# Down projections with eight sets of seven block products per column pair, evenly spaced, and the first column group's eviction four steps later

## The chip, the cores and the metric

The kernel runs on one core of a Trainium2 chip. The time is device microseconds (us) of one execution, the median of several. The engines are called by the profile's names: PE (TensorE, matrix products), DVE (VectorE), ACT (ScalarE), POOL (GpSimd) and SP (SyncE, which here only issues loads).

## What is computed

One decoder layer over 256 rows of width 2048: two feed-forward networks (FFN) of hidden width 5504 with an attention part between them. The change touches only the last product of each FFN, `@ w_out`, which both FFNs run:

```python
def swiglu(h, w_in, w_out):
    gu = h @ w_in
    g, u = jnp.split(gu, 2, axis=-1)
    return (jax.nn.silu(g) * u) @ w_out

x = x + 0.5 * rmsnorm(swiglu(h, ffn1_w_in[l], ffn1_w_out[l]), ffn1_norm_post[l])
```

`silu(g) * u` is called a below: 256 rows by 5504, that is two row tiles by 43 hidden tiles of 128. `w_out` is 5504 by 2048, four column groups of 512.

## The kernel before

**Arithmetic.** Every fp32 factor is split in a high part, rounded by a copy, and a low part, the rest. A block product (128x128 by 128x512) is three matmuls: high by high, high by low, low by high (`block`, lines 750 to 752). The weights come from memory unsplit, so that every block of them is loaded by SP into `raw` (a ring of four places), rounded by ACT to `w_hi` (`down_split` on ACT, line 1098), and its rest is subtracted by DVE to `w_lo` (`down_split` on DVE, line 1683). `w_hi` and `w_lo` are rings of four.

**Places and steps.** A down stage runs over two column pairs, called passes here: pass one makes columns 0 to 1023, pass two the rest. A pass is a list of places (`DOWN_SLOTS`), and each place is two steps. The engines count in steps: `multiplied` counts those that PE has finished, `hi_ready` and `lo_ready` those that ACT and DVE have prepared. ACT and DVE work three steps ahead of PE (`LEAD` is 3): their loop index p prepares step p + 3. ACT may write step s only when PE has finished step s - 4, since the ring has four buffers (`place_wait`). Two kinds of place:

- An ordinary place loads four hidden tiles of one column group (1 MB). Each of its steps has two weight blocks, and four block products (two row tiles each). The last place of a column group, (0, 10) or (1, 10), has three hidden tiles: its second step has one block and two products.
- A set takes two places, `SET_RAW` and `SET_SUMS`, four steps. It multiplies two hidden tiles by both column groups with seven block products instead of eight, by sums and differences of blocks of both factors. It loads four weight blocks (1 MB, two transfers, L511 and L514). DVE makes four sums of them (L1674 to L1676, the "block sums") ahead of its split of the set's first step; ACT can round the set's second step only when they are there (`set_sums`). The four steps have 2, 2, 2 and 1 weight blocks and 2, 2, 2 and 1 products.

The sums on the side of a are made once per FFN for each group of two sets: `make_sets` has DVE join high and low parts (`join`, L1549), make four sums (`sums`, L1556 to L1559, the "group sums"), then ACT rounds them (`round_sets`, L1147) and DVE takes the rest (`rest`, L1563). Groups 0 and 1 are made while the stage before still runs. Group 2 is made inside pass one, by hooks at loop indices 14, 15 and 18 of DVE and 16 of ACT.

**Order.** Nothing schedules at run time: each engine's order is the program's. A hook at index p runs before that engine's part of step p + 3. In pass one of `down_sets` DVE also has `rest_of_a` at index 13 (L1570). After the last set the four partial results in `tp` are folded into `y` (`partials`: ACT L1203, then DVE L1697 and L1698, then L1701 and L1702). `both(n, done)` adds the accumulator of a column group to `y` (L1708, "eviction") and so frees it.

**The end of pass two.** PE goes over the last steps once for row tile 0 and then again for row tile 1, eight steps in the first FFN and four in the second (`skew`). In the first FFN the last four steps' weights are put in a ring of their own (`side_hi`, `side_lo`), so that steps up to the last can be prepared without waiting for PE.

Of the kernel before, what the change touches and what calls it, by code (L numbers as in the profile page):

```python
# [27 lines left out]
P = 128  # L28
# [15 lines left out]
PAIRS = D_FF // CW  # L44
# [6 lines left out]
FAST = 2  # L51
# [39 lines left out]
    return len(FAST_PAIRS) * k + len([f for f in FAST_PAIRS if f < i])  # L91


DOWN_GROUPS = 3
DOWN_SETS = 2 * DOWN_GROUPS
SET_RAW, SET_SUMS = range(4, 6)

# [1 line left out]
def down_slots():  # L99

    s = iter(range(DOWN_SETS))

    def both():
        n = next(s)
        return [(SET_RAW, n), (SET_SUMS, n)]

    def std(*parts):
        return [(STD, (par, 4 * i, min(4, FT - 4 * i))) for par, i in parts]
    return (std((0, 3), (0, 4), (1, 3)) + both() + std((0, 5)) + both() + std((1, 4), (0, 6)) + both() + std((1, 5))
            + both() + std((0, 7), (1, 6)) + both() + std((0, 8)) + both()  # L110
            + std((0, 9), (0, 10), (1, 7), (1, 10), (1, 8), (1, 9)))


DOWN_SLOTS = down_slots()
# [127 lines left out]
def layer_kernel(nc, x, ffn1_norm_pre, ffn1_w_in, ffn1_w_out, ffn1_norm_post, mix_norm_pre, w_in,  # L242
                 diff_lambda, diff_subln, swa_sinks, w_branch_diff, w_branch_swa, w_out,
                 mix_norm_post, ffn2_norm_pre, ffn2_w_in, ffn2_w_out, ffn2_norm_post, out):
    with ExitStack() as ctx:
# [9 lines left out]
        def sb(name, shape, dt, at):  # L255
# [40 lines left out]
                  for m in range(MT)]  # L296
        assert 4 * FAST * P + (MT + 1) * CW <= FT * SEQ - spare
        places = [(r_x, r_x + 16 * FAST * P), (r_x + 32 * FAST * P, r_x + 48 * FAST * P),
                  (r_h + 4 * HALF, r_h + 4 * HALF + 16 * FAST * P)]
        assert len(places) == DOWN_GROUPS  # L300
        set_hi = [sb(f"set_hi{g}", [P, 4, 2, P], F32R, hi) for g, (hi, _) in enumerate(places)]
        set_raw = [sb(f"set_raw{g}", [P, 4, 2, P], F32, lo) for g, (_, lo) in enumerate(places)]
# [350 lines left out]
        def _(pe):  # L653
# [161 lines left out]
            def down_sets(b8, f, uses, turn_first=None):  # L815
# [20 lines left out]
                def ready(t, p):  # L836

                    kind, arg, half = DOWN_SUBS[p]
                    if p == 0:
                        pe.wait_ge(acc_free[0], 2 * (uses[0] + t))  # L840
                    if p == 2 * DOWN_SLOTS.index((STD, (1, 12, 4))):
                        pe.wait_ge(acc_free[1], 2 * (uses[1] + t))
                    if kind == STD and t == 0 and half == 0:
                        pe.wait_ge(a_ready, 2 * ((PAIRS + 1) * f + arg[1] // 4 + 1))
                    if kind == SET_RAW and half == 0:
                        if t == 0:
                            pe.wait_ge(set_ready, DOWN_GROUPS * f + arg // 2 + 1)
                        if arg == 0 and 2 * f + t > 0:
                            pe.wait_ge(partial_out, 2 * f + t)
# [187 lines left out]
        def _(act):  # L1037
# [158 lines left out]
            def down_sets(b8, f, uses, g_d, after):  # L1196
                k = 2 * f
                act.wait_ge(multiplied, 8 * b8)
                act.dma_start(gain[:], g_d[0:1, :].partition_broadcast(P)).then_inc(gain_in, 16)

                def copy_first(t):
                    act.wait_ge(multiplied, 8 * b8 + t * DOWN_LEN + SHARED_END)
                    nc.scalar.activation(y[0][:, 2 * t * CW:(2 * t + 1) * CW], tp[:, 0, :], ACT.Copy)\  # L1203
                        .then_inc(first_copied, 1)

                def square_y(n, m):
                    act.wait_ge(acc_free[n % 2], 2 * (uses[n % 2] + n // 2) + m + 1)
                    square(Q_Y[k] + 2 * n + m, y[m][:, n * CW:(n + 1) * CW], ssq[:, m, n:n + 1])

                end, last = FIRST_END, 2 * DOWN_LEN - SKEW  # L1210
                hooks = {12: lambda: round_a(f, PAIRS), 16: lambda: round_sets(f, DOWN_GROUPS - 1),
                         SHARED_END: lambda: copy_first(0), end + 1: lambda: (square_y(0, 0), square_y(0, 1)),
                         DOWN_LEN + 1: lambda: (square_y(1, 0), square_y(1, 1)),
                         DOWN_LEN + SHARED_END: lambda: copy_first(1),
                         last + 1: lambda: (square_y(2, 0), square_y(2, 1), square_y(3, 0))}
                if after is not None:
                    hooks[2 * DOWN_LEN - 1] = lambda: piece_parts(after)(0, 1)
                for p in range(2 * DOWN_LEN):
                    if p in hooks:
                        hooks[p]()  # L1220
                    down_split(b8, f, p)
                square_y(3, 1)
# [172 lines left out]
        def _(dve):  # L1395
# [143 lines left out]
            def make_sets(f, g):  # L1539

                def join():
                    dve.wait_ge(a_ready, 2 * ((PAIRS + 1) * f + g + 1))
                    if g < DOWN_GROUPS - 1:
                        dve.wait_ge(stage_ready, 2 * fast_count(f, PAIRS))
                        if f:
                            dve.wait_ge(x_saved, 16)
# [139 lines left out]
            def down_sets(b8, f, uses, factor):  # L1686
# [24 lines left out]
                def both(n, done):  # L1711
                    dve.wait_ge(multiplied, 8 * b8 + done)
                    add(n, 0)
                    add(n, 1)
# [13 lines left out]
                def first_row():  # L1728
# [3 lines left out]
                    add(3, 0)  # L1732
                    post_var(0)
                    scale_y(3, 0)
                sets = make_sets(f, DOWN_GROUPS - 1)

                def join():
                    dve.wait_ge(multiplied, 8 * b8)
                    sets[1]()
                end, n8 = FIRST_END, DOWN_LEN  # L1740
                (a0, b0), (a1, b1) = partials(0), partials(1)
                hooks = {13: lambda: rest_of_a(f, PAIRS), 14: join, 15: sets[2], 18: sets[4],
                         SHARED_END + 1: a0, SHARED_END + 2: b0, end: lambda: both(0, end),
                         end + 2: lambda: (scale_y(0, 0), scale_y(0, 1)),
                         n8: lambda: both(1, n8), n8 + 2: lambda: (scale_y(1, 0), scale_y(1, 1)),
                         n8 + SHARED_END + 1: a1, n8 + SHARED_END + 2: b1, 2 * n8 - SKEW: lambda: both(2, n8 + end)}
                update = residual(k)
# [280 lines left out]
```

## Time and profile before

| | us |
|---|---|
| median of 3 runs | 2002.24 (2002.20 to 2002.56) |
| the profiled execution, its own time | 2002.54 |
| its span in the trace | 2000.7 |
| PE busy | 1978.9 |
| DVE busy | 1471.9 |
| ACT busy | 1069.5 |
| down stage of the first FFN, in the trace | about 478 to 708 |
| down stage of the second FFN | about 1767 to 1990 |

PE is busy nearly all the time, so the number of matmuls and the gaps between them make the time. DVE and ACT only matter where PE comes to a step that they have not prepared. Times in the trace are starts, in us from the start of the span; a row's second number is its duration, which on every engine overlaps the next instruction's start somewhat, so that costs are better read from start to start.

### The profile page before, as it was taken

Reading aid. Unit: us, or ns where it says so; the run is one execution under the profiler, and the core shown is the slowest. Engines: PE = TensorE matmul, PEld = TensorE weight load, DVE = VectorE, ACT = ScalarE, POOL = GpSimd, SP = SyncE. Lnnn points to the kernel's source line nnn. Section 1 sums busy time; section 2 is a strip of 40 time slices with the busy share of each in tenths; the row PEclk is TensorE's granted clock in tenths of the full one; section 3 lists DMA queues with packets and bytes.
Section 4 is the critical chain, followed back from the end, with each engine's and each line's share of the span. In section 5 each row is a group of like instructions: output and inputs, shape, how many; then the busy total and the mean of one; then the engine's idle time right before and its main releaser. Section 6 shows DMA issues by size and latency. Waiting matters only on the chain.

```text
span 2000.7 us, 23352 instructions
## 1 busy us (share of the span) xinstructions
PE 1978.9 (99%) x9034; PEld 1642.1 (82%) x9034; DVE 1471.9 (74%) x1704; ACT 1069.5 (53%) x1384; POOL 104.8 (5%) x179
## 2 busy tenths in 40 slices
PE   8999999999999999999999999999999999999997
PEld 6888888889888878888888888888888888888886
DVE  6888888767877765556655665588888887678676
ACT  6555555545555554445655554465555554555453
POOL 0000000000000001110100000000100001000000
PEclk9999999999999999999999999999999999999999
DMA  6777777757566767864544556567777777666564
GB/s 235 239 237 236 238 238 235 259 186 242 198 212 214 246 189 235 248 211 149 163 152 148 169 189 210 189 211 241 226 249 226 235 242 248 203 224 211 183 247 141
DMA packets 206365, 427.90 MB, mean 214 GB/s; under 512 B 9985, under 2 KB 18482, under 8 KB 205106
## 3 DMA queue, kind: packets, MB, share of 16 engines
q1 hardware_dynamic: 195794, 388.16, 58.9%
q0 software_dynamic: 10000, 35.14, 6.0%
q10 hardware_dynamic: 464, 3.15, 0.4%
q8 instruction: 70, 1.15, 0.2%
q14 instruction: 37, 0.30, 0.1%
HBM read 407.80 MB, written 18.61 MB: 213 GB/s over the span
## 4 chain that ended last, share of the span: by engine, by line
PE 94%; DVE 3%; ACT 2%; issue 1%; DMA 0%; POOL 0%; DVEq 0%; POOLq 0%; ACTq 0%
PE acc L750 17%; PE acc L752 17%; PE acc L751 17%; PE acc L677 9%; PE acc L679 9%; PE acc L678 9%; PE tp L750 4%; PE tp L752 4%; PE tp L751 4%; PE tp L963 1%; PE tp L704 1%; PE tp L937 1%; ACT junk L1132 1%; ACT w_hi L1053 1%; PE tp L947 1%
## 5 line engine op out<-in xcount | busy, mean ns | idle before, releaser
L1074 ACT ACTIVATE w_hi<-raw 128x1024 fp32r<-128x1024 f32 (+1 forms) x400 | 404.1, 1023 | 314.7 <-PE acc L752 212.1
L1445 DVE TENSOR_TENSOR w_lo<-raw,w_hi 128x1024 fp32r<-128x1024 f32 (+1 forms) x400 | 465.2, 1178 | 137.4 <-ACT w_hi L1074 134.9
L1412 DVE TENSOR_TENSOR w_lo<-raw,w_hi 128x1024 fp32r<-128x1024 f32 x215 | 260.9, 1223 | 217.3 <-ACT w_hi L1053 217.1
L750 PE MATMUL acc<-w_hi,h_hi 128*128 128x512 f32 (+1 forms) x928 | 354.4, 382 | 0.6 <-DVE w_lo L1445 0.6
L751 PE MATMUL acc<-w_lo,h_hi 128*128 128x512 f32 (+1 forms) x928 | 354.1, 382 | 0.0
L752 PE MATMUL acc<-w_hi,h_lo 128*128 128x512 f32 (+1 forms) x928 | 354.0, 382 | 0.0
L1053 ACT ACTIVATE w_hi<-raw 128x1024 fp32r<-128x1024 f32 x215 | 224.5, 1055 | 195.6 <-PE acc L679 194.2
L1098 ACT ACTIVATE w_hi<-raw 128x1024 fp32r<-128x1024 f32 (+1 forms) x217 | 214.0, 996 | 196.4 <-PE acc L752 125.7
L1683 DVE TENSOR_TENSOR w_lo<-raw,w_hi 128x1024 fp32r<-128x1024 f32 (+1 forms) x217 | 244.7, 1144 | 89.6 <-ACT w_hi L1098 87.2
L677 PE MATMUL acc<-w_hi,h_hi 128*128 128x512 f32 x736 | 292.9, 398 | 5.3 <-DVE w_lo L1412 5.1
L679 PE MATMUL acc<-w_hi,h_lo 128*128 128x512 f32 x736 | 287.8, 391 | 0.0
L678 PE MATMUL acc<-w_lo,h_hi 128*128 128x512 f32 x736 | 287.3, 390 | 0.0
L750 PE MATMUL acc<-w_hi,a_hi 128*128 128x512 f32 x528 | 205.6, 389 | 0.4 <-DVE w_lo L1683 0.4
L751 PE MATMUL acc<-w_lo,a_hi 128*128 128x512 f32 x528 | 205.4, 389 | 0.0
L752 PE MATMUL acc<-w_hi,a_lo 128*128 128x512 f32 x528 | 205.4, 389 | 0.0
L750 PEld LDWEIGHTS acc<-w_hi,h_hi 128*128 128x128 f32 x928 | 174.2, 188 | 33.3 <-DVE w_lo L1445 1.8
L752 PEld LDWEIGHTS acc<-w_hi,h_lo 128*128 128x128 f32 x928 | 174.2, 188 | 31.4
L751 PEld LDWEIGHTS acc<-w_lo,h_hi 128*128 128x128 f32 x928 | 174.2, 188 | 31.0
L677 PEld LDWEIGHTS acc<-w_hi,h_hi 128*128 128x128 f32 x736 | 138.8, 189 | 33.9 <-issue 4.5
L679 PEld LDWEIGHTS acc<-w_hi,h_lo 128*128 128x128 f32 x736 | 138.7, 188 | 29.8
L678 PEld LDWEIGHTS acc<-w_lo,h_hi 128*128 128x128 f32 x736 | 139.0, 189 | 27.4
L750 PEld LDWEIGHTS acc<-w_hi,a_hi 128*128 128x128 f32 x528 | 99.1, 188 | 21.6 <-DVE w_lo L1683 1.2
(210 smaller groups left out, 2368.3 us busy)
## 6 DMA issues: line engine op xcount, KB each, us to landing
raw<-in_ffn_w_in SPq DMA_DIRECT2D x126, 1024.0 KB, 5.1
raw<-in_w_in SPq DMA_DIRECT2D x68, 1024.0 KB, 5.3
raw<-in_ffn_w_out SPq DMA_DIRECT2D x56, 1024.0 KB, 5.2
raw<-in_ffn_w_in SPq DMA_DIRECT2D x68, 512.0 KB, 4.4
raw<-in_ffn_w_out SPq DMA_DIRECT2D x48, 512.0 KB, 5.1
raw<-in_w_out SPq DMA_DIRECT2D x16, 1024.0 KB, 5.1
bounce<-blocks POOLq DMA_DIRECT2D x26, 512.0 KB, 3.7
blocks<-bounce POOLq DMA_DIRECT2D x104, 128.0 KB, 3.8
```

What stands on the lines that cost most here:

```text
L677: nc.tensor.matmul(o, xh, wh, start=first, stop=False)
L678: nc.tensor.matmul(o, xh, wl, start=False, stop=False)
L679: mm = nc.tensor.matmul(o, xl, wh, start=False, stop=last)
L750: nc.tensor.matmul(o[:, 0:width], x[0], wh, start=first, stop=False)
L751: nc.tensor.matmul(o[:, 0:width], x[0], wl, start=False, stop=False)
L752: return nc.tensor.matmul(o[:, 0:width], x[1], wh, start=False, stop=last)
L1053: nc.scalar.activation(hi, raw[:, g % 4, s % 2 * 2:s % 2 * 2 + 2], ACT.Copy).then_inc(hi_ready, 1)
L1074: nc.scalar.activation(w_hi[:, s % 4, 0:n], raw[:, g % 4, s % 2 * 2:s % 2 * 2 + n], ACT.Copy)\
L1098: nc.scalar.activation(w_parts(s)[0][:, 0:n], raw[:, g % 4, s % 2 * 2:s % 2 * 2 + n], ACT.Copy)\
L1412: nc.vector.tensor_tensor(lo, raw[:, g % 4, s % 2 * 2:s % 2 * 2 + 2], hi.bitcast(F32), ALU.subtract).then_inc(lo_ready, 1)
L1445: nc.vector.tensor_tensor(w_lo[:, s % 4, 0:n], raw[:, g % 4, s % 2 * 2:s % 2 * 2 + n], w_hi[:, s % 4, 0:n].bitcast(F32), ALU.subtract).the ...
L1683: nc.vector.tensor_tensor(lo[:, 0:n], raw[:, g % 4, s % 2 * 2:s % 2 * 2 + n], hi[:, 0:n].bitcast(F32), ALU.subtract).then_inc(lo_ready, 1)
```

## The change

There are eight sets per pass where there were six: hidden tiles 12 to 15, which were the ordinary places (0, 3) and (1, 3), become sets 6 and 7, with a fourth group for their sums of a. In the list of places exactly one ordinary place now stands between each two sets; before it was one or two. A pass has 14 ordinary places and 8 sets, 60 steps, where it had 16 and 6, 56 steps. The group made for sets 4 and 5 (group 2) has its rest one index later; group 3 is made by hooks at indices 26, 27 and 31. The eviction of the first column group and what follows it in pass one move four indices on.

```diff
-DOWN_GROUPS = 3
+DOWN_GROUPS = 4
...
-    return (std((0, 3), (0, 4), (1, 3)) + both() + std((0, 5)) + both() + std((1, 4), (0, 6)) + both() + std((1, 5))
-            + both() + std((0, 7), (1, 6)) + both() + std((0, 8)) + both()
-            + std((0, 9), (0, 10), (1, 7), (1, 10), (1, 8), (1, 9)))
+    return (std((0, 4), (0, 5), (1, 4)) + both() + std((1, 5)) + both() + std((0, 6)) + both() + std((1, 6))
+            + both() + std((0, 7)) + both() + std((0, 8)) + both() + std((0, 9)) + both() + std((0, 10)) + both()
+            + std((1, 7), (1, 10), (1, 8), (1, 9)))
...
-                  (r_h + 4 * HALF, r_h + 4 * HALF + 16 * FAST * P)]
+                  (r_h + 4 * HALF, r_h + 4 * HALF + 16 * FAST * P), (r_h + 2 * HALF, r_h + 10 * HALF)]
...
-                hooks = {12: lambda: round_a(f, PAIRS), 16: lambda: round_sets(f, DOWN_GROUPS - 1),
-                         SHARED_END: lambda: copy_first(0), end + 1: lambda: (square_y(0, 0), square_y(0, 1)),
+                hooks = {12: lambda: round_a(f, PAIRS), 17: lambda: round_sets(f, 2), 29: lambda: round_sets(f, 3),
+                         SHARED_END: lambda: copy_first(0), end + 5: lambda: (square_y(0, 0), square_y(0, 1)),
...
-                hooks = {13: lambda: rest_of_a(f, PAIRS), 14: join, 15: sets[2], 18: sets[4],
-                         SHARED_END + 1: a0, SHARED_END + 2: b0, end: lambda: both(0, end),
-                         end + 2: lambda: (scale_y(0, 0), scale_y(0, 1)),
+                hooks = {13: lambda: rest_of_a(f, PAIRS), 14: join, 15: sets[2], 19: sets[4], 26: more[1], 27: more[2], 31: more[4],
+                         SHARED_END + 1: a0, SHARED_END + 2: b0, end + 4: lambda: both(0, end),
+                         end + 6: lambda: (scale_y(0, 0), scale_y(0, 1)),
```

`FIRST_END` and `SHARED_END` are worked out from the list: before they are 48 and 44, after both are 52.

**First place: DVE in pass one of the first FFN, from the split of step 17 on.** Before:

```order
L1683 TENSOR_TENSOR w_lo<-raw,w_hi 128x1024
L1556 TENSOR_TENSOR set_raw_79<-joined_0_85,joined_1_86 128x256
L1557 TENSOR_TENSOR set_raw_79<-joined_1_86 128x256
L1558 TENSOR_TENSOR set_raw_79<-set_raw_79,joined_0_85 128x256
L1559 TENSOR_TENSOR set_raw_79<-joined_0_85,set_raw_79 128x256
L1683 TENSOR_TENSOR w_lo<-raw,w_hi 128x1024 x2
L1674 TENSOR_TENSOR raw<-raw 128x1024
L1675 TENSOR_TENSOR raw<-raw 128x512
L1676 TENSOR_TENSOR raw<-raw 128x512
L1683 TENSOR_TENSOR w_lo<-raw,w_hi 128x1024
L1563 TENSOR_TENSOR set_lo_82<-set_raw_79,set_hi_76 128x1024
```

After, from the same split:

```order
L1683 TENSOR_TENSOR w_lo<-raw,w_hi 128x1024
L1556 TENSOR_TENSOR set_raw_80<-joined_0_88,joined_1_89 128x256
L1557 TENSOR_TENSOR set_raw_80<-joined_1_89 128x256
L1558 TENSOR_TENSOR set_raw_80<-set_raw_80,joined_0_88 128x256
L1559 TENSOR_TENSOR set_raw_80<-joined_0_88,set_raw_80 128x256
L1674 TENSOR_TENSOR raw<-raw 128x1024
L1675 TENSOR_TENSOR raw<-raw 128x512
L1676 TENSOR_TENSOR raw<-raw 128x512
L1683 TENSOR_TENSOR w_lo<-raw,w_hi 128x1024 x3
L1683 TENSOR_TENSOR w_lo<-raw,w_hi 128x512
L1563 TENSOR_TENSOR set_lo_84<-set_raw_80,set_hi_76 128x1024
```

The two splits that stood between the group sums and the block sums of the next set are gone, since one ordinary place is. The same eleven rows come a second time in the changed kernel, twelve steps later, for group 3.

**Second place: DVE at the end of pass two of the first FFN, from the folding of the partial results on.** Before:

```order
L1697 TENSOR_TENSOR y_55<-y_54,tp 128x512
L1698 TENSOR_TENSOR y_54<-y_55,tp 128x512
L1683 TENSOR_TENSOR w_lo<-raw,w_hi 128x1024
L1701 TENSOR_TENSOR y_55<-y_55,tp 128x512
L1702 TENSOR_TENSOR y_55<-y_55,tp 128x512
L1683 TENSOR_TENSOR w_lo<-raw,w_hi 128x1024 x2
L1683 TENSOR_TENSOR w_lo<-raw,w_hi 128x512
L1683 TENSOR_TENSOR side_lo<-raw,side_hi_92 128x1024 x3
L1708 TENSOR_TENSOR y_54<-y_54,acc 128x512
L1708 TENSOR_TENSOR y_55<-y_55,acc 128x512
L1683 TENSOR_TENSOR side_lo<-raw,side_hi_92 128x1024
```

After:

```order
L1697 TENSOR_TENSOR y_55<-y_54,tp 128x512
L1698 TENSOR_TENSOR y_54<-y_55,tp 128x512
L1683 TENSOR_TENSOR side_lo<-raw,side_hi_95 128x1024
L1701 TENSOR_TENSOR y_55<-y_55,tp 128x512
L1702 TENSOR_TENSOR y_55<-y_55,tp 128x512
L1683 TENSOR_TENSOR side_lo<-raw,side_hi_95 128x1024 x2
L1708 TENSOR_TENSOR y_54<-y_54,acc 128x512
L1708 TENSOR_TENSOR y_55<-y_55,acc 128x512
L1683 TENSOR_TENSOR side_lo<-raw,side_hi_95 128x1024
```

The folding now falls within the last eight steps, among the splits of the last four (side_lo), and the eviction follows two splits later.

## Rows read from the trace of the kernel before

**Rows 1.** The page: busy PE, and the chain that ended last
```profile
PE 1978.9 (99%) x9034; PEld 1642.1 (82%) x9034; DVE 1471.9 (74%) x1704; ACT 1069.5 (53%) x1384; POOL 104.8 (5%) x179
PE 94%; DVE 3%; ACT 2%; issue 1%; DMA 0%; POOL 0%; DVEq 0%; POOLq 0%; ACTq 0%
```

**Rows 2.** Waits, 478 to 708 us: engine line <- releaser: total us, times, longest
```profile
DVE w_lo L1683 <- ACT w_hi L1098: 41.1, 41, 1.6
...
PE acc L750 <- DVE w_lo L1683: 0.2, 1, 0.2
```

**Rows 3.** Timeline of PE: start, duration, line, operation, idle before; at step 21
```profile
518.60 0.39 PE L752 MATMUL tp<-w_hi,a_lo 128*128 128x512 f32 x1
519.17 0.50 PE L750 MATMUL acc<-w_hi,a_hi 128*128 128x512 f32 x1 [0.18 <-DVE w_lo L1683]
519.51 0.40 PE L751 MATMUL acc<-w_lo,a_hi 128*128 128x512 f32 x1
```

**Rows 4.** Timeline of PE: the same step of the second FFN
```profile
1807.73 0.50 PE L750 MATMUL acc<-w_hi,a_hi 128*128 128x512 f32 x1 [0.18 <-DVE w_lo L1683]
```

**Rows 5.** Timeline of PE: the last set's last product, then the step behind
```profile
670.94 0.39 PE L750 MATMUL tp<-w_hi,set_hi 128*128 128x512 f32 x1
...
671.62 0.39 PE L750 MATMUL acc<-w_hi,a_hi 128*128 128x512 f32 x1
```

**Rows 6.** Timeline of PE: the start of step 18, pass one
```profile
512.03 0.39 PE L750 MATMUL acc<-w_hi,a_hi 128*128 128x512 f32 x1
```

**Rows 7.** Timeline of DVE: the splits of steps 17 to 22 and between
```profile
507.00 1.22 DVE L1683 TENSOR_TENSOR w_lo<-raw,w_hi 128x1024 fp32r<-128x1024 f32 x1
508.15 0.42 DVE L1556 TENSOR_TENSOR set_raw<-joined,joined 128x256 f32<-128x256 f32 x1
...
509.74 1.22 DVE L1683 TENSOR_TENSOR w_lo<-raw,w_hi 128x1024 fp32r<-128x1024 f32 x1
511.90 1.22 DVE L1683 TENSOR_TENSOR w_lo<-raw,w_hi 128x1024 fp32r<-128x1024 f32 x1 [0.94 <-ACT w_hi L1098]
513.04 1.22 DVE L1674 TENSOR_TENSOR raw<-raw 128x1024 f32<-128x1024 f32 x1
...
515.63 1.22 DVE L1683 TENSOR_TENSOR w_lo<-raw,w_hi 128x1024 fp32r<-128x1024 f32 x1
516.76 1.22 DVE L1563 TENSOR_TENSOR set_lo<-set_raw,set_hi 128x1024 fp32r<-128x1024 f32 x1
517.90 2.35 DVE L1683 TENSOR_TENSOR w_lo<-raw,w_hi 128x1024 fp32r<-128x1024 f32 x2
```

**Rows 8.** Timeline of ACT in the same stretch
```profile
509.85 1.06 ACT L1147 ACTIVATE set_hi<-set_raw 128x1024 fp32r<-128x1024 f32 x1 [2.62 <-DVE set_raw L1559]
510.82 1.99 ACT L1098 ACTIVATE w_hi<-raw 128x1024 fp32r<-128x1024 f32 x2
515.74 2.62 ACT L1098 ACTIVATE w_hi<-raw 128x1024 fp32r<-128x1024 f32 x3 [2.93 <-DVE raw L1676]
```

**Rows 9.** Timeline of DVE: pass two of the first FFN, behind the last set
```profile
669.57 2.53 DVE L1683 TENSOR_TENSOR w_lo<-raw,w_hi 128x1024 fp32r<-128x1024 f32 x2 [1.00 <-ACT w_hi L1098]
672.29 1.83 DVE L1683 TENSOR_TENSOR w_lo<-raw,w_hi 128x1024 fp32r<-128x1024 f32 x2 [0.19 <-ACT w_hi L1098]
674.04 0.68 DVE L1697 TENSOR_TENSOR y<-y,tp 128x512 f32<-128x512 f32 x1
...
676.91 0.68 DVE L1701 TENSOR_TENSOR y<-y,tp 128x512 f32<-128x512 f32 x1
...
678.35 1.23 DVE L1683 TENSOR_TENSOR w_lo<-raw,w_hi 128x1024 fp32r<-128x1024 f32 x1
...
686.37 1.28 DVE L1708 TENSOR_TENSOR y<-y,acc 128x512 f32<-128x512 f32 x2
687.57 1.22 DVE L1683 TENSOR_TENSOR side_lo<-raw,side_hi 128x1024 fp32r<-128x1024 f32 x1
```

**Rows 10.** Timeline of ACT there: rounding of a single weight block
```profile
672.64 0.62 ACT L1098 ACTIVATE w_hi<-raw 128x512 fp32r<-128x512 f32 x1
```

More of the change, by code:

```diff
@@ L840, in ready @@
                         pe.wait_ge(acc_free[0], 2 * (uses[0] + t))
-                    if p == 2 * DOWN_SLOTS.index((STD, (1, 12, 4))):
+                    if p == 2 * DOWN_SLOTS.index((STD, (1, 16, 4))):
                         pe.wait_ge(acc_free[1], 2 * (uses[1] + t))
@@ L1542, in join @@
                     dve.wait_ge(a_ready, 2 * ((PAIRS + 1) * f + g + 1))
-                    if g < DOWN_GROUPS - 1:
+                    if g < 2:
                         dve.wait_ge(stage_ready, 2 * fast_count(f, PAIRS))
@@ L1734, in first_row @@
                     scale_y(3, 0)
-                sets = make_sets(f, DOWN_GROUPS - 1)
+                sets, more = make_sets(f, 2), make_sets(f, 3)
                 def join():
```

## The prediction, made before the changed kernel was run

> **What bounds the kernel now.** I read the page first: PE is busy 99% of the span, and the chain that ended last is PE for 94% [rows 1]. A matmul removed is therefore worth its whole distance to the next one, and any gap that appears on PE is lost in full. Next the waits of one down stage: DVE waited for ACT 41 times (41.1 us), ACT in its turn for PE, and PE for DVE only once [rows 2]. So DVE and ACT are ahead of PE and held back by the ring of four buffers; what they have in hand is a lead that cannot grow. The change takes work from PE and gives work to DVE, and packs that work closer. So the third look is the timeline, where the lead is least.
>
> There it has already run out once per FFN. At step 21 of pass one a matmul starts 0.57 us behind the last instead of 0.23, and its follower 0.34 behind instead of 0.23: 0.45 us lost [rows 3]. The second FFN has the same gap [rows 4]. It falls where DVE has made the group sums of group 2, the block sums of a set and the rest of group 2 within a few steps [rows 7].
>
> **What the change takes away.** Two sets more per pass save two block products, in two passes and two FFNs: eight. Three matmuls, the last product of a set, take 671.62 - 670.94 = 0.68 us from start to start [rows 5]. Eight times 0.68 is 5.44 us off PE. All of it is on the path, since nothing else fills PE there.
>
> A page weighs against this price. The trace has one matmul with its weight load every 0.227 us [rows 5]. The Trainium skill ("TensorE: Matmul & The Clock Gate", section Back-to-back issue gap) gives about 131 ns as the sustained spacing at 512 columns, by which a product would be 0.39 us and the saving 3.1, so that the sum below would end 2.3 us later. The measured spacing decides.
>
> **What it adds to DVE.** From start to start DVE needs 1.14 us for a split of two weight blocks, about 0.61 for one block, 2.59 for the block sums of a set (513.04 to 515.63) and 1.59 for the group sums (508.15 to 509.74) [rows 7, 9]. One set and one ordinary place in turn cost DVE 2.59 + 3 x 1.14 + 0.61 + 2 x 1.14 = 8.9 us, and PE 7 + 8 products, 10.2 us. So the alternation alone is sustainable with 1.3 us in hand per turn, and I cost it at nothing in the second passes; PE is the cover. Loads are the same 1 MB per place or set, on nearly the same clock, and POOL's order does not change. SP issues one more transfer per added set, and nobody waits for that.
>
> **The stalls at group 2, step by step.** Up to the group sums nothing changes in DVE's order or in PE's steps, so the measured starts hold. Before: group sums at 508.15, split of step 18 at 509.74, PE at step 18 at 512.03 [rows 6, 7]. Afterwards step 18 is the first of a set, and its block sums come ahead of its split.
> - Step 18: 509.74 + 2.59 = 512.33 is the new start of its split. PE can start 1.27 after a split's start (517.90 to 519.17, [rows 3, 7]): 513.60, against 512.03. PE waits 1.57.
> - Step 20: ACT may round step 19 about 0.11 after the block sums (515.74 against 515.63, [rows 7, 8]): 512.44. It then rounds the group (0.97, from 509.85 to 510.82, [rows 8]), because that hook stands ahead of step 20, and is at step 20 at 512.44 + 1.94 = 514.38. DVE's split follows 1.08 later (510.82 to 511.90, [rows 7, 8]): 515.46, and PE can start at 516.73. PE would be there at 513.60 + 4 x 0.68 = 516.32. It waits 0.41.
> - Step 22: split of step 21 at 516.60, then 0.61, then the group's rest 1.14 (516.76 to 517.90, [rows 7]), split of step 22 at 518.35, PE at 519.62. PE would be there at 516.73 + 3 x 0.68 = 518.77. It waits 0.85.
>
> Together 2.83, and 0.12 for the slow first matmul behind a wait [rows 3]; behind the earlier waits of a chain that cost is absorbed by the next wait. That is 2.95 us.
>
> **Group 3** is new work in pass one: join, group sums, ACT's rounding, rest, with hooks at 26, 27 and 31 where group 2 has 14, 15 and 19, twelve steps later in a list that repeats every six. From step 22 to step 28 DVE gains 1.3 us per turn, which brings it back to where ACT waits for PE: a lead of 0.82 us at the first step behind a set (split at 669.57, done at 670.80, PE there at 671.62, [rows 5, 9]). Group 2 starts from the same position. So group 3 costs 2.95 once more. Four groups in two FFNs: 11.8 us. The old gap, 2 x 0.45 = 0.9, goes, since it is the same chain.
>
> **The end of pass two in the first FFN.** Here PE takes the last eight steps for row tile 0 alone, at 0.68 per weight block. Before, the folding of the partial results came ahead of these eight; now it comes among them, and the eviction of column group 2 two splits later. Take T for the start of the step behind the last set, 671.62 before [rows 5]; the shapes of the next four steps are the same. Folding starts at T + 2.42, since 674.04 is that [rows 9]. A pair of adds takes 1.44 (676.91 to 678.35), so the split of step 116 is at T + 3.86, and ready for PE at T + 5.13; ACT has its block by then, being done at T + 1.5 with the one before [rows 10]. PE, after seven weight blocks, arrives at T + 4.76 and waits 0.37. Split 1.14, second pair 1.44: the split of step 117 is at T + 6.44, PE can start at T + 7.71 and would be there at T + 6.49: 1.22. Step 118 is in time. Step 119 comes after two splits and the eviction (1.20, 686.37 to 687.57, [rows 9]): T + 9.92, ready at T + 11.19, PE there at T + 10.43: 0.76. With two slow first matmuls that makes 2.35 + 0.24 = 2.6 us. The second FFN keeps its last four steps for this, and there each of steps 112 to 115 takes PE its full 2.72 or 1.36: the folding stays covered, nothing is added.
>
> The eviction in pass one, four indices later, is hidden: DVE does it behind step 58's split, while PE has 5 us of prepared steps, and PE needs the bank only at step 60. Without that cover it would cost 1.2 per FFN.
>
> **The sum.** -5.44 + 11.8 + 2.6 - 0.9 = +8.0 us. Against the profiled execution, 2002.54, that gives 2010.6; it stands 0.3 above the median of the runs shown. From the median, 2002.24, I take **2010.2 us**, 0.4% slower. Where the unseen costs lie: the slow first matmul is 0.12 at each of the nine new waits of the first FFN and six of the second at most, or nothing, 0.5 us down and 0.9 up. A reading off by 0.15 us at each of the four groups' starts is 0.6. So the forecast's own range is 2008 to 2012.
>
> **Rivals.**
> *The lead covers it (faster).* If DVE's added work found 3 us in hand at step 18, nothing of it would reach PE, and 5.44 and 0.9 would be gained: 1995.9. It decides at step 18: the split must be done before 512.03. The lead there is 512.03 - 510.96 = 1.07 us now [rows 6, 7], 2.59 are put in front, and two splits of cover are taken away. The old gap at step 21 speaks against this too [rows 3]. Chance 0.05.
> *Only one group stalls (same).* If DVE had regained more than one full step before group 3, as behind two ordinary places, or ACT's rounding stood in nobody's way, one group of the two and the end would be spared in part: 5.9 less, and half of the end, 2003. The ring speaks against it: a lead that the ring caps at 0.82 behind a set is not made larger by more time [rows 5, 9]. Chance 0.08.
> *The alternation itself does not hold (slower still).* Seven turns per pass at 8.9 against 10.2 us leave 1.3. If the closer block sums delay ACT, or loads land later, so that a turn takes 10.4, each of 28 turns would add 0.2: 2016. For it speaks that ACT waits for the block sums in each set [rows 8]; against it, that some sets stand one ordinary place apart already, and PE waits for a split only once in the whole stage [rows 2]. Chance 0.10.
>
> **Numbers.** Forecast 0.77, rivals 0.05, 0.08 and 0.10. A measurement of this kernel can tell about 0.2%, 4.0 us, from no change: same is 1998.2 to 2006.2. Faster has the first rival, 0.05; same has the second and a little of the forecast's lower edge, 0.10; slower the rest, 0.85. The range for 8 in 10 takes the forecast's own and a part of either side: 2006.8 to 2013.
>
> **What would show it.** In the changed trace PE should wait for w_lo (line 1683) in the first passes at steps 18, 20, 22, 30, 32 and 34, longest at 18 and 30 with 1.6 us each, in both FFNs alike, and at 116, 117 and 119 only in the first FFN; second passes dense; PE busy less by 5.4 but the span longer by 8. DVE should have no idle time from step 17's split to the block sums of step 24 but some 0.9 us ahead of step 20's split, released by ACT. I am wrong if PE's waits in the down stages add up to less than 9 us, if the second passes have gaps, or if a product takes another time than 0.68 us.

## The result, and the profile after

The changed kernel takes 2010.51 us (median of 5 runs, 2010.23 to 2011.49) against 2002.49 for the kernel before (5 runs). The ratio is 1.0041, with a 95% interval of 1.003 to 1.0053: 0.4% slower, 8.0 us, where 2010.2 was predicted. The profiled execution has a span of 2009.2 us against 2000.7.

On the page PE is busy for 1.5 us less than before [rows 1] and the span is 8.5 us longer. Section 1, the kernel after:

```profile
PE 1977.4 (98%) x9010; PEld 1636.4 (81%) x9010; DVE 1511.2 (75%) x1758; ACT 1082.8 (54%) x1402; POOL 105.4 (5%) x179
```

The 24 matmuls are gone (9034 to 9010). DVE is busy 39.3 us more. Where the time went is in the waits of the first FFN's down stage (478 to 714 us; engine, line, what it waited for, total us, times, longest), the kernel after:

```profile
PE acc L750 <- DVE w_lo L1683: 4.3, 4, 1.5
PE acc L750 <- DVE side_lo L1683: 1.4, 3, 0.8
```

Before, PE waited there for DVE once, 0.2 us [rows 2]. Timeline of PE, the kernel after: the starts of steps 18, 20, 22, 30 and 34 of pass one, then of steps 116, 117 and 119.

```profile
513.51 0.47 PE L750 MATMUL acc<-w_hi,a_hi 128*128 128x512 f32 x1 [1.50 <-DVE w_lo L1683]
...
516.12 0.39 PE L752 MATMUL acc<-w_hi,set_lo 128*128 128x512 f32 x1
516.53 0.50 PE L750 MATMUL tp<-w_hi,set_hi 128*128 128x512 f32 x1
...
519.49 0.47 PE L750 MATMUL acc<-w_hi,a_hi 128*128 128x512 f32 x1 [0.63 <-DVE w_lo L1683]
...
536.88 0.47 PE L750 MATMUL acc<-w_hi,a_hi 128*128 128x512 f32 x1 [1.50 <-DVE w_lo L1683]
542.87 0.47 PE L750 MATMUL acc<-w_hi,a_hi 128*128 128x512 f32 x1 [0.62 <-DVE w_lo L1683]
688.85 0.50 PE L750 MATMUL acc<-side_hi,a_hi 128*128 128x512 f32 x1 [0.21 <-DVE side_lo L1683]
691.30 0.50 PE L750 MATMUL acc<-side_hi,a_hi 128*128 128x512 f32 x1 [0.78 <-DVE side_lo L1683]
694.77 0.50 PE L750 MATMUL acc<-side_hi,a_hi 128*128 128x512 f32 x1 [0.45 <-DVE side_lo L1683]
```

The bracket counts from the modelled end of the matmul before. The loss is read from start to start instead, less the usual 0.23: 1.67 at 513.51, 0.18 at 516.53, 0.79 at 519.49, the same at step 30 to 34, then 0.37, 0.94 and 0.61. The slow first matmul behind each, 0.31 or 0.34 us to its follower instead of 0.23, adds some 0.1. The second FFN repeats the first pass and has nothing at its end (timeline of PE, the kernel after):

```profile
1807.90 0.47 PE L750 MATMUL acc<-w_hi,a_hi 128*128 128x512 f32 x1 [1.50 <-DVE w_lo L1683]
1813.88 0.47 PE L750 MATMUL acc<-w_hi,a_hi 128*128 128x512 f32 x1 [0.61 <-DVE w_lo L1683]
```

How the chain runs at steps 17 to 24, where rows 7 and 8 are before, is seen on DVE (timeline, the kernel after):

```profile
507.96 0.41 DVE L1556 TENSOR_TENSOR set_raw<-joined,joined 128x256 f32<-128x256 f32 x1
...
509.55 1.22 DVE L1674 TENSOR_TENSOR raw<-raw 128x1024 f32<-128x1024 f32 x1
...
512.15 2.43 DVE L1683 TENSOR_TENSOR w_lo<-raw,w_hi 128x1024 fp32r<-128x1024 f32 x2
515.25 1.83 DVE L1683 TENSOR_TENSOR w_lo<-raw,w_hi 128x1024 fp32r<-128x1024 f32 x2 [0.67 <-ACT w_hi L1098]
516.99 1.22 DVE L1563 TENSOR_TENSOR set_lo<-set_raw,set_hi 128x1024 fp32r<-128x1024 f32 x1
518.13 2.35 DVE L1683 TENSOR_TENSOR w_lo<-raw,w_hi 128x1024 fp32r<-128x1024 f32 x2
```

and on ACT, the same stretch:

```profile
512.26 1.06 ACT L1098 ACTIVATE w_hi<-raw 128x1024 fp32r<-128x1024 f32 x1 [5.20 <-DVE raw L1676]
513.23 1.04 ACT L1147 ACTIVATE set_hi<-set_raw 128x1024 fp32r<-128x1024 f32 x1
514.17 3.46 ACT L1098 ACTIVATE w_hi<-raw 128x1024 fp32r<-128x1024 f32 x4
```

The group sums at 507.96 are followed at once by the block sums at 509.55, so that the split of step 18 starts at 512.15 and PE at 513.51. ACT, which had waited 5.20 us for the block sums, rounds step 19, then the group, then step 20 at 514.17. DVE waits for that 0.67 us (0.83 from start to start, where about 0.9 was forecast), with its own list of work overdue. The rest of the group at 516.99 delays step 22.

### The profile page after: what moved, and what is told of

The parts are those of the page before. It is cut to its first block, busy times and chain, and to the rows that moved or that the text cites. A ratio compares the mean times of both kernels' runs of the same rounds, so it can differ in the third digit from the quotient of the medians.

```text
span 2009.2 us, 23418 instructions
## 1 busy us (share of the span) xinstructions
PE 1977.4 (98%) x9010; PEld 1636.4 (81%) x9010; DVE 1511.2 (75%) x1758; ACT 1082.8 (54%) x1402; POOL 105.4 (5%) x179
## 3 DMA queue, kind: packets, MB, share of 16 engines
q8 instruction: 69, 1.13, 0.2%
## 4 chain that ended last, share of the span: by engine, by line
PE 58%; DVE 2%; ACT 1%; issue 1%; DMA 1%; POOL 0%; DVEq 0%; POOLq 0%; ACTq 0%
PE acc L677 8%; PE acc L679 8%; PE acc L678 8%; PE acc L750 8%; PE acc L752 8%; PE acc L751 8%; PE tp L752 2%; PE tp L750 2%; PE tp L751 2%; PE tp L963 1%; PE tp L937 1%; PE tp L947 1%; DMA blocks<-bounce 0%; DVE w_lo L1683 0%; PE tp L704 0%
## 5 line engine op out<-in xcount | busy, mean ns | idle before, releaser
L1074 ACT ACTIVATE w_hi<-raw 128x1024 fp32r<-128x1024 f32 (+1 forms) x400 | 404.0, 1023 | 314.7 <-PE acc L752 212.5
L1445 DVE TENSOR_TENSOR w_lo<-raw,w_hi 128x1024 fp32r<-128x1024 f32 (+1 forms) x400 | 464.9, 1177 | 137.5 <-ACT w_hi L1074 135.0
L1098 ACT ACTIVATE w_hi<-raw 128x1024 fp32r<-128x1024 f32 (+1 forms) x233 | 225.6, 984 | 195.7 <-DVE raw L1676 80.8
L1683 DVE TENSOR_TENSOR w_lo<-raw,w_hi 128x1024 fp32r<-128x1024 f32 (+1 forms) x233 | 257.7, 1130 | 57.5 <-ACT w_hi L1098 55.6
L750 PE MATMUL acc<-w_hi,a_hi 128*128 128x512 f32 x480 | 187.4, 390 | 8.5 <-DVE w_lo L1683 8.5
L752 PE MATMUL acc<-w_hi,a_lo 128*128 128x512 f32 x480 | 186.8, 389 | 0.0
L751 PE MATMUL acc<-w_lo,a_hi 128*128 128x512 f32 x480 | 186.8, 389 | 0.0
L750 PEld LDWEIGHTS acc<-w_hi,a_hi 128*128 128x128 f32 x480 | 90.1, 188 | 30.1 <-issue 11.6
```

The costliest lines, as they stand in the source:

```text
L750: nc.tensor.matmul(o[:, 0:width], x[0], wh, start=first, stop=False)
L751: nc.tensor.matmul(o[:, 0:width], x[0], wl, start=False, stop=False)
L752: return nc.tensor.matmul(o[:, 0:width], x[1], wh, start=False, stop=last)
L1074: nc.scalar.activation(w_hi[:, s % 4, 0:n], raw[:, g % 4, s % 2 * 2:s % 2 * 2 + n], ACT.Copy)\
L1098: nc.scalar.activation(w_parts(s)[0][:, 0:n], raw[:, g % 4, s % 2 * 2:s % 2 * 2 + n], ACT.Copy)\
L1445: nc.vector.tensor_tensor(w_lo[:, s % 4, 0:n], raw[:, g % 4, s % 2 * 2:s % 2 * 2 + n], w_hi[:, s % 4, 0:n].bitcast(F32), ALU.subtract).the ...
```

## The experiments

**The group work spread out (e1_spread).** The theory, called packing below: the waits come from where the parts of the group work stand, not from how much there is in a pass. The rival, called volume: a first pass of eight sets is too much for DVE and ACT wherever it stands.

```diff
-                hooks = {12: lambda: round_a(f, PAIRS), 17: lambda: round_sets(f, 2), 29: lambda: round_sets(f, 3),
+                hooks = {12: lambda: round_a(f, PAIRS), 18: lambda: round_sets(f, 2), 36: lambda: round_sets(f, 3),
...
-                hooks = {13: lambda: rest_of_a(f, PAIRS), 14: join, 15: sets[2], 19: sets[4], 26: more[1], 27: more[2], 31: more[4],
+                hooks = {13: lambda: rest_of_a(f, PAIRS), 4: join, 6: sets[2], 19: sets[4], 24: more[1], 31: more[2], 38: more[4],
```

> The changed kernel with its list of places as it is, and only the work for groups 2 and 3 moved: on DVE join, group sums and rest at indices 4, 6, 19 for group 2 and 24, 31, 38 for group 3, ACT's roundings at 18 and 36. The same instructions in all, none of the three parts next to another. Packing theory (the waits come from the group's parts standing beside the block sums, within one turn of a set and an ordinary place): each part alone fits in the 1.3 us that DVE has in hand per turn and the 0.8 us of lead, so all PE waits of the first passes go, 4 x 2.8 plus the slow first matmuls, 11.8 us; the end of pass two in the first FFN stays with 2.1 to 2.6. Time 1998.7. Volume theory (DVE and ACT have too much to do in a first pass of eight sets, wherever it stands): the waits move to other steps and keep most of their sum; time 2008 to 2010.

Measured: 1998.61 us (ratio 0.9982 to before, 0.9972 to 0.9991), 11.9 us less than the changed kernel, 11.8 expected. From the waits of this kernel, 478 to 708 us:

```profile
PE acc L750 <- DVE side_lo L1683: 1.5, 3, 0.8
```

There is no line of PE waiting for w_lo left in that stage, nor a gap of PE in the second FFN's; the three waits for side_lo at the end of pass two stand as they were. Packing holds, volume is out: the same instructions, elsewhere in the list, turn 0.4% slower into 0.2% faster.

**ACT's rounding one index later (e2_round).** Is ACT a link of the chain?

```diff
-                hooks = {12: lambda: round_a(f, PAIRS), 17: lambda: round_sets(f, 2), 29: lambda: round_sets(f, 3),
+                hooks = {12: lambda: round_a(f, PAIRS), 18: lambda: round_sets(f, 2), 30: lambda: round_sets(f, 3),
```

> The changed kernel with ACT's rounding of groups 2 and 3 one index later (18 and 30), nothing else. If ACT's rounding ahead of step 20 is a link of the chain, as the prediction says: the wait at steps 20 and 32 (0.2 to 0.4 us) goes, and the chain's end at 22 and 34 comes 0.6 us earlier, since DVE can split step 20 at 514.6 instead of 515.5; four groups, 2.4 us, time 2008.1. If DVE alone makes the chain: the sum of the waits stays, time 2010.5. The waits at steps 18 and 30 stay 1.6 under both.

Measured: 2007.92 us (1.0027, 1.0016 to 1.0038), 2.6 less than the changed kernel, 2.4 expected. Timeline of ACT and then of DVE in this kernel:

```profile
512.14 2.01 ACT L1098 ACTIVATE w_hi<-raw 128x1024 fp32r<-128x1024 f32 x2 [5.20 <-DVE raw L1676]
514.05 1.04 ACT L1147 ACTIVATE set_hi<-set_raw 128x1024 fp32r<-128x1024 f32 x1
```

```profile
512.02 4.32 DVE L1683 TENSOR_TENSOR w_lo<-raw,w_hi 128x1024 fp32r<-128x1024 f32 x4
516.25 1.22 DVE L1563 TENSOR_TENSOR set_lo<-set_raw,set_hi 128x1024 fp32r<-128x1024 f32 x1
```

DVE now makes four splits without a gap and has the rest of the group at 516.25 instead of 516.99. The first waits are unchanged (1.67 at step 18), those at 20 and 32 are gone, those at 22 and 34 are 0.49 instead of 0.79. So the place of one instruction of 1 us, which comes four times (two groups in two FFNs), on an engine that is busy 54% of the time, cost 2.6 us.

**Group 3 left out (e4_nogroup3).** Sets 6 and 7 multiply by the parts of group 2. The lines shown are PE's choice of parts and DVE's hooks; ACT's rounding at 29 goes too, and the semaphore counts are those of three groups.

```diff
-                    g = s // 2
+                    g = min(s // 2, 2)
...
-                hooks = {13: lambda: rest_of_a(f, PAIRS), 14: join, 15: sets[2], 19: sets[4], 26: more[1], 27: more[2], 31: more[4],
+                hooks = {13: lambda: rest_of_a(f, PAIRS), 14: join, 15: sets[2], 19: sets[4],
```

> The changed kernel without the work for group 3 (join, sums, rounding, rest): sets 6 and 7 multiply by the parts of group 2, so that the result is another. All else, the 56 block products of the sets per pass among it, stays. Packing theory: the waits at steps 30, 32 and 34 go, 2.95 us in each FFN, the others stay: 5.9 less, 2004.6. If the waits there come from the density of the sets, not from the group's work: under 1 us less, 2010.

Measured: 2004.96 us (1.0013, 1.0003 to 1.0023), 5.6 less, 5.9 expected. In both FFNs the gaps at steps 30, 32 and 34 are gone and those at 18, 20 and 22 unchanged (1.66, 0.22, 0.76). The density of the sets alone makes no wait here.

**Another list of places (e3_list).** Two ordinary places ahead of the first set, and (0, 10) behind the last one, so that the partial results are folded before the eight steps that PE takes row tile by row tile. The groups' hooks move with their sets, by two, and so do those of the last hidden tiles' a (`round_a`, `rest_of_a`).

```diff
-    return (std((0, 4), (0, 5), (1, 4)) + both() + std((1, 5)) + both() + std((0, 6)) + both() + std((1, 6))
-            + both() + std((0, 7)) + both() + std((0, 8)) + both() + std((0, 9)) + both() + std((0, 10)) + both()
-            + std((1, 7), (1, 10), (1, 8), (1, 9)))
+    return (std((0, 4), (1, 4)) + both() + std((1, 5)) + both() + std((0, 5)) + both() + std((0, 6)) + both() + std((1, 6))
+            + both() + std((0, 7)) + both() + std((0, 8)) + both() + std((0, 9)) + both() + std((0, 10))
+            + std((1, 7), (1, 10), (1, 8), (1, 9)))
```

> The changed kernel with two ordinary places instead of three ahead of the first set and one, (0, 10), behind the last, so that the folding of the partial results begins before the eight steps that PE takes row tile by row tile; the hooks of the groups move with their sets, two steps earlier. Packing theory: the first passes keep their waits; at the end of pass two of the first FFN the wait for the folding shrinks from 2.1 to 2.6 us to 0.7 to 0.9, what the eviction ahead of the last step costs; time 2008.9. If the end's waits come from the ring of the last four steps or from late loads, not from the folding: unchanged, 2010.5.

Measured: 2009.21 us (1.0034, 1.0022 to 1.0047), 1.3 less, 1.6 expected. The gaps of the first passes are as they were. At the end of pass two of the first FFN 0.18 and 0.38 us are left of 0.37, 0.94 and 0.61. With their slow first matmuls that is 0.8 us of 2.3. So 1.5 us of the end's loss are the folding among the last splits, and it is separate from the groups' loss. Of the rest, 0.38 stands ahead of the last step, behind the eviction.

**Both together (e5_both).** The list of the last experiment, with the group work spread. Shown are the new lines of hooks; the list is as above.

```diff
+                hooks = {11: lambda: round_a(f, PAIRS), 8: lambda: round_sets(f, 2), 34: lambda: round_sets(f, 3),
...
+                hooks = {12: lambda: rest_of_a(f, PAIRS), 3: join, 5: sets[2], 11: sets[4], 22: more[1], 29: more[2], 35: more[4],
```

> The list of e3_list together with spread group work as in e1_spread (DVE at 3, 5, 11 and 22, 29, 35, ACT's roundings at 8 and 34). If the two effects are separate and add up: 2010.5 - 11.9 - 1.3 = 1997.3, passes without waits but for 0.5 us at the end of pass two of the first FFN; 0.26% faster than the kernel before. If they share their cause: 1998.6, as e1_spread.

Measured: 1997.01 us (0.9973, 0.9963 to 0.9983), against 1997.3 expected. It is the fastest kernel of the study, 13.5 us below the changed one and 5.4 below the one before. The two effects add up.

**The last eviction behind the last split (e6_evict).** To take away the 0.38 us that is left ahead of the last step, the eviction of column group 2 moves behind its split.

```diff
-                         n8 + SHARED_END + 1: a1, n8 + SHARED_END + 2: b1, 2 * n8 - SKEW: lambda: both(2, n8 + end)}
+                         n8 + SHARED_END + 1: a1, n8 + SHARED_END + 2: b1}
...
-                    hooks[at] = lambda: (first_row(), update(0, 1))
+                    hooks[at] = lambda: (both(2, n8 + end), first_row(), update(0, 1))
```

> e5_both with the eviction of column group 2 at the end of pass two one index later, behind the split of the last step instead of ahead of it. Packing theory: the last wait there (0.4 us and its slow first matmul) goes, 0.5 us less than e5_both, 1996.8. Rival: the eviction then delays the squares and the scaling that stand ahead of the update of the first row tile, PE waits for that instead, and the time is e5_both's or up to 1 us more.

Measured: 1998.18 us (0.9978, 0.9969 to 0.9987), 1.2 more than the kernel above, where 0.5 less was my expectation; the rival, up to 1 us more, came nearer. Timeline of DVE, first in the kernel above and then in this one:

```profile
684.89 1.28 DVE L1708 TENSOR_TENSOR y<-y,acc 128x512 f32<-128x512 f32 x2
686.08 1.22 DVE L1683 TENSOR_TENSOR side_lo<-raw,side_hi 128x1024 fp32r<-128x1024 f32 x1
687.22 1.29 DVE L1720 TENSOR_TENSOR y<-y,gain 128x512 f32<-128x512 f32 x2
689.05 0.69 DVE L1708 TENSOR_TENSOR y<-y,acc 128x512 f32<-128x512 f32 x1 [0.55 <-PE acc L752]
```

```profile
686.23 1.28 DVE L1708 TENSOR_TENSOR y<-y,acc 128x512 f32<-128x512 f32 x2
687.70 1.51 DVE L1720 TENSOR_TENSOR y<-y,gain 128x512 f32<-128x512 f32 x2 [0.19 <-ACT junk L1132]
689.13 0.68 DVE L1708 TENSOR_TENSOR y<-y,acc 128x512 f32<-128x512 f32 x1
```

The gap ahead of the last step is gone, and from the first matmul of the stage to the start of its last PE needs 0.5 us less (224.73 and 224.19). But the add of the finished row tile at 689.13, which before waited for PE, now waits for the scaling that the eviction has pushed back, and starts no earlier than at 689.05. PE stands 0.4 us longer further down, at the transposes of the updated rows (timeline of PE, this kernel):

```profile
704.33 0.44 PE L704 MATMUL tp<-ident,xs 128*128 128x128 f32 x2 [0.46 <-DVE xs L1522]
```

That explains why nothing is gained. The spans differ by 0.6 us and the medians by 1.2. Of the 0.6, PE loses 0.3 in the attention part, at 753.94, where DVE has waited 6.5 us for POOL's blocks (6.2 in the kernel above, without a gap of PE). As to the medians, five of the eleven executions show a mean granted clock of 0.997, where all nine of the kernel above show 0.998 or 0.999; these five took 1998.28 to 1999.16 us, the other six 1997.00 to 1998.18. The kept trace is one of the six, so what happens in the five is not shown, and what makes this kernel slower beyond the break-even stays open.

**The gap of the kernel before (e7_oldgap).** Its group 2 spread, nothing else. The lines shown are DVE's hooks; ACT's rounding moves from 16 to 18.

```diff
-                hooks = {13: lambda: rest_of_a(f, PAIRS), 14: join, 15: sets[2], 18: sets[4],
+                hooks = {13: lambda: rest_of_a(f, PAIRS), 4: join, 6: sets[2], 19: sets[4],
```

> The kernel before with only the work for its group 2 spread (DVE at 4, 6 and 19, ACT at 18). By the prediction the gap at step 21 was the same chain: it goes in both FFNs, 0.9 us less, 2001.5. With e6_evict it gives the price of the eight products: 2001.5 - 1996.8 leaves 4.7, and 5.4 once what still waits at the end of e6_evict is taken off. If the gap at 21 came from the density of sets alone: 2002.4.

Measured: 2001.35 us, against 2002.36 for the kernel before beside it. The ratio is 0.9995, with an interval of 0.9986 to 1.0004, so the time alone does not tell it from no change; the trace does: the gap at step 21 [rows 3, 4] is gone in both FFNs, and the medians differ by the 0.9 that it cost and 0.1. The price of the eight products follows from this kernel and the fastest: 2001.35 - 1997.01 = 4.3, and the fastest still has 0.57 us of gaps and two slow first matmuls, 0.8 in all: 5.1, against 5.44. (The expectation named e6_evict for this; since that kernel came out slower for reasons of its own, it would leave 3.2 before what still waits there is taken off.) The traces give the price without the attention part. The down stage of the second FFN has no wait in this kernel nor in e1_spread; from its first matmul to the start of its last it takes 1988.94 - 1763.37 = 225.57 us here and 1985.99 - 1763.08 = 222.91 there. Four products are 2.66 us, 0.67 each and 5.3 for eight.

**How much DVE has in hand per turn (e9_twice, e8_once).** The prediction costed the alternation of sets and single ordinary places at nothing, on 1.3 us in hand per turn. To find the edge, the first block sum of each set in the second passes is made twice, and three times, on top of the spread kernel.

```diff
-                    link(nc.vector.tensor_tensor(v[:, 0:2, :], x[:, 2:4, :], x[:, 1:3, :], ALU.subtract))
+                    for _ in range(1 + (2 if p + LEAD >= DOWN_LEN else 0)):
+                        link(nc.vector.tensor_tensor(v[:, 0:2, :], x[:, 2:4, :], x[:, 1:3, :], ALU.subtract))
```

> e1_spread with the first block sum (L1674) made three times instead of once in each set of the second passes, same values: 2 x 1.25 us more of DVE per turn of a set and an ordinary place. DVE's turn is then 8.9 + 2.5 = 11.4 us against PE's 10.2: PE waits in every turn of the second passes, about 1.2 to 1.4 us in each, some 15 turns: 18 to 22 us more than e1_spread, 2017 to 2021, none of it in the first passes. If DVE had more in hand per turn than 1.3 us: under 10 us more.

> e1_spread with the first block sum (L1674) made twice in each set of the second passes, same values: 1.25 us more of DVE per turn, 8.9 + 1.25 = 10.15 us against PE's 10.2. If what DVE has in hand per turn is the whole 1.3 us, as the prediction says: no waits in the turns, at most one behind the last set, time within 1 us of e1_spread's 1998.6. If the ring takes a part of it (ACT may round the first step behind a set only when PE has finished that set's first step, so that DVE is idle there even when it is late elsewhere): 0.1 to 0.3 us with each turn, 2 to 5 us in all, 2001 to 2003.

Measured: 2022.23 us with two added (1.0096, 1.008 to 1.0112), 23.6 more than the spread kernel, a little over the expected 18 to 22. PE loses 1.34 us in each of six turns and 2.0 in the seventh, in both FFNs; with the slow first matmuls that is 10.8 per FFN, 21.6 in all. The rest of the profiled execution (2024.30 us, the longest of the four) is the clock. Right behind the seventh wait of each FFN the granted clock falls to 0.50, 1.2 GHz instead of 2.4: from 684.6 to 688.0 us and from 1985.1 to 1988.5. Before it PE had stood still for 1.34 to 2.0 us in every turn of 11.7; by the rise it had gone on without a wait since 684.00. A matmul then follows another after 0.43 us instead of 0.23 (timeline of PE):

```profile
685.37 0.63 PE L751 MATMUL tp<-w_lo,a_hi 128*128 128x512 f32 x1
685.79 0.63 PE L752 MATMUL tp<-w_hi,a_lo 128*128 128x512 f32 x1
```

That costs about 1.6 us each time. In the ten other traces the clock stays at 2.4 GHz from about 16 us to the last 9. The other executions of this kernel took 2020.63, 2022.22 and 2022.24 us; that they lack one or both of the falls would fit, but no trace of them is kept.

With one added: 2003.10 us (1.0002, 0.9993 to 1.0012), 4.5 more. That is the second reading, at the top of its 2001 to 2003: seven gaps per FFN, six of 0.08 us, each with its slow first matmul, and one of 0.75. Timeline of DVE, the kernel with one added (its lines are one further down):

```profile
628.94 2.48 DVE L1675 TENSOR_TENSOR raw<-raw 128x1024 f32<-128x1024 f32 x2
631.45 0.69 DVE L1676 TENSOR_TENSOR raw<-raw 128x512 f32<-128x512 f32 x1
632.18 0.69 DVE L1677 TENSOR_TENSOR raw<-raw 128x512 f32<-128x512 f32 x1
632.79 6.66 DVE L1684 TENSOR_TENSOR w_lo<-raw,w_hi 128x1024 fp32r<-128x1024 f32 x6
639.36 2.48 DVE L1675 TENSOR_TENSOR raw<-raw 128x1024 f32<-128x1024 f32 x2
```

A turn is 639.36 - 628.94 = 10.42 us, 0.27 more than its work of 10.15. The six splits take 6.57 instead of 6.31. In the same trace ACT rounds the two steps behind the set at 635.82 and 637.12, each just when PE has finished the set's first and second step, and DVE starts their splits 1.1 us later. So a quarter of a microsecond per turn is the ring's, and what is really in hand is 1.0 to 1.1 us, not 1.3.

```profile
634.06 0.50 PE L750 MATMUL acc<-w_hi,a_hi 128*128 128x512 f32 x1
634.40 0.39 PE L751 MATMUL acc<-w_lo,a_hi 128*128 128x512 f32 x1
```

These rows (timeline of PE, the same kernel) are one of the small gaps: the first of a set's matmuls, with 0.34 us to its follower.

## Why the prediction was right

**The terms.** From the first matmul of a down stage to the start of its last, the first FFN's took 226.94 us before and 232.09 after, the second's 226.05 and 228.85: +5.15 and +2.80. The working gives -2.72 + 2 x 2.95 + 2.6 - 0.45 = +5.33 for the first, and without the end +2.73 for the second. The remaining 0.6 us of the longer span lie in the attention part at 761 to 785 us, where DVE waits up to 6.7 us for the blocks that POOL sends through memory, 5.9 before, and PE stands for two short moments, at 761.47 and 783.39. The change's own edits don't reach there. Over all eleven traces the part between the two down stages goes with that wait: 1061.6 to 1061.7 us in the five where DVE's longest wait for the blocks there is 6.2 us or less, 1062.0 to 1062.5 in the six where it is 6.5 or more. What makes it longer in some was not tried; in the medians of before and after the 0.6 does not appear.

**The saving.** Eight products at 0.68 us, 5.44; the medians of the experiments leave 5.1, the down stages of two kernels without waits 5.3. The 24 matmuls are gone from the page. Its busy PE, though, fell by 1.5 us and not by the 5.4 that I forecast: a matmul counts 0.39 us as busy where the next starts after 0.23, so that its tail covers the first 0.16 of every gap, and the slow first matmul counts as busy too. Fifteen waits less the two of before, at 0.26, make 3.4 of the missing 3.9; 0.2 more lie outside the down stages, and the rest was not looked for. The busy time was the wrong number to forecast; the count and the starts show the saving. The 131 ns per matmul that the page of the Trainium skill ("TensorE: Matmul & The Clock Gate", section Back-to-back issue gap) states would have left a saving of 3.1. The measurement decides: in the second FFN's down stage of e7_oldgap, without a wait, a matmul with its weight load comes every 225.57 / 995 = 0.227 us.

**The group stalls.** Places and sizes were as forecast at step 18 (1.57 forecast, 1.67 measured) and 22 (0.85, 0.79). Step 20 was too large (0.41, 0.18). Two things make the difference. PE started step 18 1.36 us behind the start of its split (512.15 to 513.51) and not 1.27, which is the 0.10 missing at step 18 as well; and the slow first matmul, which I counted only at a chain's end, put PE back by another 0.1. So PE came later to step 20, while ACT's next rounding (514.17, 0.94 behind the group's instead of 0.97) and DVE's split (515.25, 3.10 behind the split of step 18 instead of 3.13) kept the forecast pace, and the wait shrank. The 1.36 stands at steps 18, 22, 30 and 34 of both FFNs, where the kernel has PE wait for a second semaphore ahead of the step (`set_ready` or `a_ready`); at steps 20 and 32, at the gap of before and in all second passes, where it has only `lo_ready` to wait for, it is 1.27 or 1.28. No run takes the second wait away, so that this is the cause is not shown. Per chain the waits are 2.64, 2.9 with the slow matmuls, against 2.95: that the sum is so near owes something to luck, since the errors of its parts have opposite signs; two groups in two FFNs gave 11.9 in the spread kernel, against 11.8.

**Group 3** starts from the same position as group 2: its three gaps are those of group 2 to 0.03 us, and leaving it out gave 5.6 of the 5.9.

**The end of pass two in the first FFN.** Gaps 0.37, 0.94 and 0.61 against 0.37, 1.22 and 0.76, at the forecast steps. The later two are smaller for two reasons: the second pair of adds took 1.32 us (688.71 to 690.03) and not 1.44, and PE, put back by 0.1 by each slow first matmul, came later. With the slow matmuls the end costs 2.3 of the 2.6. The second FFN has none, as forecast. Timeline of DVE, the kernel after, where rows 9 are before:

```profile
687.57 1.23 DVE L1683 TENSOR_TENSOR side_lo<-raw,side_hi 128x1024 fp32r<-128x1024 f32 x1
688.71 0.68 DVE L1701 TENSOR_TENSOR y<-y,tp 128x512 f32<-128x512 f32 x1
...
690.03 2.35 DVE L1683 TENSOR_TENSOR side_lo<-raw,side_hi 128x1024 fp32r<-128x1024 f32 x2
692.30 1.28 DVE L1708 TENSOR_TENSOR y<-y,acc 128x512 f32<-128x512 f32 x2
693.50 1.22 DVE L1683 TENSOR_TENSOR side_lo<-raw,side_hi 128x1024 fp32r<-128x1024 f32 x1
```

Folding, splits and eviction alternate as the order said, and nothing is idle between them.

**The rivals.** That the lead covers the added work, and that only one group stalls, are both out by the gaps at 18 and 30. That the alternation itself does not hold is out for this kernel: from 543.2 to 688.8 us PE has no pause. But it was nearer than I thought. I had 1.3 us per turn, and a little over 1.0 is there.

**The sum itself.** Its four terms make +8.06, which was written as 8.0; from the median that is 2010.3. Against the measured +8.0 the terms that could be read apart are -5.3, +11.9, +2.3 and -0.9: a saving forecast 0.1 too large and group stalls 0.1 too small, against an end 0.3 too large. The errors cancel in part.

**What the prediction did not see** is that the chosen positions, not the eight sets, are the cost. All its rows were about where the group work stands, and it could have said that moving it gives 1998.7 us.

## What to carry to other kernels

- When an engine that feeds the critical one is handed more work, don't compare totals but the longest run of work without a pause: here DVE has about 1 us in hand in each turn of 10.2, and 4 us of group work cost 3 us of PE time where join, sums and block sums stood within two steps and nothing where its parts stood two or more steps from one another.
- Write down each ring's lead at the place of the edit (here 1.07 us at step 18) and add the new instructions in the program's order, on every engine that the chain passes; an ACT instruction of 1 us ahead of the next rounding, four times in the kernel, was worth 2.6 us in all.
- A wait taken away at the end of a stage is only a gain if what follows does not run on its own chain; moving the eviction behind the last split gave the 0.4 us back at the next transposes.

## What the runs showed of the hardware

- A matmul that starts behind a wait has its follower 0.31 to 0.34 us behind it instead of 0.23 (513.51 to 513.82 in the kernel after, [rows 3] before). So even a wait of 0.08 us costs about 0.2 (six per FFN in e8_once).
- From the start of DVE's split to the start of the matmul that waits for it pass 1.27 to 1.28 us; 1.36 to 1.37 at the steps where PE has a second semaphore to wait for (513.51, 519.49, 536.88 and 542.87 in the kernel after).
- The granted clock of one execution fell from 2.4 to 1.2 GHz twice within the kernel, each time right behind a wait of PE of 2.0 us that followed six of 1.34, and cost 1.6 us each (e9_twice).
- DVE's durations on the timeline (1.22 us for 128x1024) are longer than its pace: in a row it takes 1.13 to 1.14 each in most places, and a block sum whose follower depends on it 1.25 to 1.26. Both were the same in the traces of all eleven kernels.
